# Reordering the turnovers between the sublayers of a two-layer diffusion trunk on one core

**Profile.** How to read it: one execution, slowest core, us unless ns; L and a number is a source line. 1 busy time by engine, 2 the same in 40 slices (tenths; PEclk the granted TensorE clock), 3 DMA queues, 4 the chain that set the end, 5 groups by cost and what they waited for, 6 DMA issues and landing times.

```text
span 1597.4 us, 26083 instructions
## 1 busy us (share of the span) xinstructions
PE 1543.8 (97%) x10631; PEld 1508.4 (94%) x10631; DVE 1085.6 (68%) x1975; ACT 688.0 (43%) x1202; POOL 50.3 (3%) x50
## 2 busy tenths in 40 slices
PE   5999999999989899999999999999999999999999
PEld 4999999989868889999999999999999989999999
DVE  5678889774679887878946788885553885344332
ACT  4433334464556574333334533334453265333333
POOL 2000000002102000000000000000000000000000
PEclk9999999999999999999999999999999999999999
DMA  9765656567321265655645455654453354443311
GB/s 326 249 201 169 199 184 224 185 218 217 94 89 55 79 199 165 204 185 179 201 149 193 159 176 192 197 189 161 142 182 126 106 181 137 132 133 125 104 62 39
DMA packets 255654, 259.77 MB, mean 163 GB/s; under 512 B 6625, under 2 KB 253842, under 8 KB 255538
## 3 DMA queue, kind: packets, MB, share of 16 engines
q1 hardware_dynamic: 250528, 253.25, 49.1%
q10 hardware_dynamic: 4114, 2.84, 0.6%
q0 software_dynamic: 896, 2.06, 0.5%
HBM read 255.50 MB, written 2.62 MB: 162 GB/s over the span
## 4 chain that ended last, share of the span: by engine, by line
PE 83%; DVE 9%; ACT 3%; issue 3%; POOL 1%; ACTq 0%; DMA 0%; DVEq 0%; POOLq 0%
PE bank L445 25%; PE bank L446 24%; PE bank L447 24%; DVE PARTS L1123 1%; DVE WL L414 1%; PE bank L467 1%; PE bank L1649 1%; ACT WH L400 1%; PE bank L469 1%; PE bank L468 1%; DVE X L1189 1%; DVE HL L1152 1%; DVE SUMS L1454 1%; POOL WL L414 1%; PE bank L1830 1%
## 5 line engine op out<-in xcount | busy, mean ns | idle before, releaser
L414 DVE TENSOR_TENSOR WL<-RAW,WH 128x1024 fp32r<-128x1024 f32 (+1 forms) x335 | 398.5, 1194 | 420.4 <-ACT WH L400 419.6
L400 ACT ACTIVATE WH<-RAW 128x1024 fp32r<-128x1024 f32 (+1 forms) x344 | 357.5, 1043 | 607.0 <-PE bank L447 593.3
L445 PE MATMUL bank<-HH,WH 128*128 128x384 f32 x1664 | 564.5, 339 | 7.9 <-DVE WL L414 3.5
L447 PE MATMUL bank<-HH,WL 128*128 128x384 f32 x1664 | 561.0, 337 | 0.0
L446 PE MATMUL bank<-HL,WH 128*128 128x384 f32 x1664 | 560.9, 337 | 0.0
L445 PEld LDWEIGHTS bank<-HH,WH 128*128 128x128 f32 x1664 | 314.7, 189 | 10.0 <-issue 3.9
L446 PEld LDWEIGHTS bank<-HL,WH 128*128 128x128 f32 x1664 | 314.5, 189 | 0.0
L447 PEld LDWEIGHTS bank<-HH,WL 128*128 128x128 f32 x1664 | 314.4, 189 | 0.0
L445 PE MATMUL bank<-AH,WH 128*128 128x384 f32 x704 | 237.4, 337 | 0.0
L447 PE MATMUL bank<-AH,WL 128*128 128x384 f32 x704 | 237.0, 337 | 0.0
L446 PE MATMUL bank<-AL,WH 128*128 128x384 f32 x704 | 237.0, 337 | 0.0
(11 more groups left out here) (249 smaller groups left out, 1465.0 us busy)
## 6 DMA issues: line engine op xcount, KB each, us to landing
RAW<-in_ffn_w_in SPq DMA_DIRECT2D x88, 1024.0 KB, 5.1
RAW<-in_mod_w SPq DMA_DIRECT2D x72, 1024.0 KB, 5.0
RAW<-in_ffn_w_out SPq DMA_DIRECT2D x32, 1024.0 KB, 5.1
RAW<-in_ab_w_in SPq DMA_DIRECT2D x16, 1024.0 KB, 6.4
RAW<-in_ffn_w_out SPq DMA_DIRECT2D x16, 768.0 KB, 4.5
RAW<-in_cv_w_in SPq DMA_DIRECT2D x12, 1024.0 KB, 5.2
RAW<-in_ab_w_out SPq DMA_DIRECT2D x4, 1024.0 KB, 5.1
RAW<-in_cv_w_out SPq DMA_DIRECT2D x4, 1024.0 KB, 5.2
```

The lines of the kernel that those rows point to most:

```text
L400: e.activation(WH[:, (2 * m + b) % 4, 0:nk, :], RAW[:, p, 0:nk, b * P:(b + 1) * P], ACT.Copy).then_inc(half_hi, 1)
L414: e.tensor_tensor(WL[:, k, 0:nk, :], RAW[:, p, 0:nk, b * P:(b + 1) * P], WH[:, k, 0:nk, :].bitcast(F32), ALU.subtract).then_inc(half_ready, 1)
L445: e.matmul(out, WH[:, k, kk, :], xh(kk), start=(first and kk == 0), stop=False)
L447: mm = e.matmul(out, WL[:, k, kk, :], xh(kk), start=False, stop=(last and kk == nk - 1))
```

**Starting point.**

| what | value |
|---|---|
| time, median of 3 (lowest, highest) | 1601.13 us (1598.25, 1602.56) |
| profiled execution, its own time | 1599.43 us |
| profiled execution, span | 1597.4 us |
| TensorE busy | 1543.8 us, 97% |
| VectorE busy | 1085.6 us, 68% |
| ScalarE busy | 688.0 us, 43% |
| granted TensorE clock, mean | 0.994 |
| first turnover: first matmul of the next four projections starts | 323.77 us |
| starts of three scaled tiles in a row (L1138, VectorE) | 327.20, 329.31, 331.43 us |
| one full tile on VectorE (L1145, two instructions) | 0.66 us |
| transposes with the identity (L1918, 56 records) | 10.8 us in all |

**Reference program.**

```python
def rmsnorm(x, g):
    xf = x.astype(jnp.float32)
    y = xf * lax.rsqrt(jnp.mean(xf * xf, axis=-1, keepdims=True) + EPS)
    return (y * g.astype(jnp.float32)).astype(x.dtype)

def adaln(cond, w, b):
    return (jax.nn.silu(cond) @ w + b)[:, None, :]

def pre_norm(x, mod, j, g):
    return rmsnorm(x, g) * (1 + mod_chunk(mod, 3 * j + 1)) + mod_chunk(mod, 3 * j)

def post_residual(x, out, mod, j, g, w):
    return x + w * mod_chunk(mod, 3 * j + 2) * rmsnorm(out, g)

def swiglu(h, w_in, w_out):
    gate, up = jnp.split(h @ w_in, 2, axis=-1)
    return (jax.nn.silu(gate) * up) @ w_out
...
# layer 0: ffn, HGRN2 and neighbourhood-attention mixer ("even"), ffn
# layer 1: ffn, short convolution mixer ("odd"), ffn
xs = post_residual(xs, swiglu(pre_norm(xs, mod_s, 0, norm_pre[l, 0]), ...), mod_s, 0, norm_post[l, 0], 0.5)
```

**Change tried.** The halves of the last three output slots of an ffn with summed groups go in another order: all of tile 6, then all of tile 7, and the splitting on ScalarE and VectorE and the freeing of ring slots follow that order. The early sums of those turnovers go ahead of the last half of tile 7. Sums are made in four strips of 32 tokens, and over 16 instead of 44 equal columns. The modulation group of a turnover is computed by one loop with all four slots at once (`mod_four`), in pieces between the sums and ahead of `first_four`; its turning to columns comes one projection later. The spreads are transposes. The small steps between sums and root use PSUM for one value; the scaled tile goes to bank 7 instead of two SBUF buffers, the first updated tile to bank 3; the full tiles are all made by ScalarE. In `pe_four` the high x high products of a step come first, then low x high, then high x low.

```diff
-SUM_COLS = 44
+SUM_COLS = 16
...
+LAST_THREE = 9
+
+
+def in_turn(st):
+
+    return st[:3] == "out" and int(st[-1]) in SUMMED
+
+
+def half_of(st, n, b):
+
+    return 2 * LAST_THREE + 3 * b + n - LAST_THREE if in_turn(st) and n >= LAST_THREE else 2 * n + b
+
+
+def slot_of(st, h):
+
+    if in_turn(st) and h >= 2 * LAST_THREE:
+        b, n = divmod(h - 2 * LAST_THREE, 3)
+        return LAST_THREE + n, b
+    return divmod(h, 2)
...
             H = 2 * stages[st]["m"]
             kh = [(H + b) % 4 for b in range(4)]
-            high_ready(order[0])
-            for b in range(4):
-                e.wait_ge(half_ready, H + b + 1)
-                e.matmul(outs[b], WH[:, kh[b], order[0], :], HH[:, order[0], :], start=True, stop=False)
-                e.matmul(outs[b], WL[:, kh[b], order[0], :], HH[:, order[0], :], start=False, stop=False)
-            ready(order[0])
-            for b in range(4):
-                e.matmul(outs[b], WH[:, kh[b], order[0], :], HL[:, order[0], :], start=False, stop=False)
-            yield
-            for kk in order[1:len(order) - tail]:
+            for kk in order[:len(order) - tail]:
+                first = kk == order[0]
+                high_ready(kk)
+                for b in range(4):
+                    if first:
+                        e.wait_ge(half_hi, H + b + 1)
+                    e.matmul(outs[b], WH[:, kh[b], kk, :], HH[:, kk, :], start=first, stop=False)
+                for b in range(4):
+                    if first:
+                        e.wait_ge(half_ready, H + b + 1)
+                    e.matmul(outs[b], WL[:, kh[b], kk, :], HH[:, kk, :], start=False, stop=False)
                 ready(kk)
                 for b in range(4):
-                    e.matmul(outs[b], WH[:, kh[b], kk, :], HH[:, kk, :], start=False, stop=False)
                     e.matmul(outs[b], WH[:, kh[b], kk, :], HL[:, kk, :], start=False, stop=False)
-                    e.matmul(outs[b], WL[:, kh[b], kk, :], HH[:, kk, :], start=False, stop=False)
                 yield
             for kk in order[len(order) - tail:]:
+                high_ready(kk)
                 ready(kk)
             for b in range(4):
                 for kk in order[len(order) - tail:]:
...
+            def h_source(s, d):
+
+                return cols3(bank[7]) if s else TT[:, d % 2, :]
+
+            def high_parts(s):
...
+                        a = act.activation(HH[:, d, t0:t1], h_source(s, d)[:, t0:t1], ACT.Identity,
                                            bias=MOD[:, 24 * s + d, g:g + 1], scale=CA[:, s, d, g:g + 1])
                     a.then_inc(h_hi, 1)
-                    if d >= first_full:
+                    if s:
                         act.wait_ge(h_ready, 8 * s + d - 1)
                         for g, (t0, t1) in enumerate(GROUPS):
-                            a = act.activation(TT[:, 2 + d % 2, t0:t1], TT[:, d % 2, t0:t1], ACT.Identity,
+                            a = act.activation(TT[:, 2 + d % 2, t0:t1], h_source(s, d)[:, t0:t1], ACT.Identity,
                                                bias=MOD[:, 24 * s + d, g:g + 1], scale=CA[:, s, d, g:g + 1])
                         a.then_inc(h_full, 1)
-                if SUBLAYERS[s][0] == "ffn":
...
-                out_tile(s, OUT, st, n, 0, 6)
+                if s not in SUMMED:
+                    out_tile(s, OUT, st, n, 0, 6)
                 nxt[0]()
                 tile_squares(s, st, n, 1, 7)
-                nxt[1]()
                 if s == 5:
+                    nxt[1]()
                     x_rows_out(0)
                     x_rows_out(1)
                     tile_scaled(s, OUT, 7)
...
                         x_rows_out(at)
                     return
                 root(sum_out(bank[0], 0), 0, (stat_done, 2 * s + 1))
+                nxt[1]()
+                root(STAT[:, 4, :], 5, (sum_step, 5 * (s + 1)))
                 act.wait_ge(xy_done, 8 * s + 8)
                 tile_scaled(s, OUT, 7)
-                root(STAT[:, 4, :], 5, (sum_step, 5 * (s + 1)))
-                high_parts(s + 1, 2)
-                mod_rows_out(between(s + 1))
+                high_parts(s + 1)
 
             def ffn(s):
                 f, st = SUBLAYERS[s][1], f"in{s}"
...
                                        ACT.Copy).then_inc(act_hi, 1)
                     if s in SUMMED and j in FOLD_IN:
...
-                if d >= 2:
-                    dve.wait_ge(h_hi, 8 * s + d - 1)
-                    dve.wait_ge(h_full, 8 * s + d - 1)
-                dve.tensor_tensor(TT[:, d % 2, :], X[:, d, :], cols3(bank[5]), ALU.mult).then_inc(h_scaled, 1)
+                if s and d == 0:
+                    dve.wait_ge(out_done, 4 + 8 * s)
+                elif s:
+                    dve.wait_ge(h_hi, 8 * s + d)
+                    dve.wait_ge(h_full, 8 * s + d)
+                elif d >= 2:
+                    dve.wait_ge(h_hi, d - 1)
+                    dve.wait_ge(h_full, d - 1)
+                dve.tensor_tensor(cols3(bank[7]) if s else TT[:, d % 2, :], X[:, d, :], cols3(bank[5]),
+                                  ALU.mult).then_inc(h_scaled, 1)
 
             def full(s, d):
                 dve.wait_ge(h_scaled, 8 * s + d + 1)
...
+            def scaled_y(OUT, d):
+
+                return OUT[:, d, :] if d else cols3(bank[3])
+
             def scale_y(s, OUT, d):
                 dve.wait_ge(row_bcast, 2 * s + 2)
                 dve.wait_ge(out_done, 4 + 8 * s + d + 1)
-                dve.tensor_tensor(OUT[:, d, :], OUT[:, d, :], cols3(bank[4]), ALU.mult).then_inc(y_scaled, 1)
+                dve.tensor_tensor(scaled_y(OUT, d), OUT[:, d, :], cols3(bank[4]), ALU.mult).then_inc(y_scaled, 1)
 
             def add_y(OUT, d, n):
                 dve.wait_ge(y_scaled, n)
-                dve.tensor_tensor(X[:, d, :], X[:, d, :], OUT[:, d, :], ALU.add).then_inc(x_new, 1)
+                dve.tensor_tensor(X[:, d, :], X[:, d, :], scaled_y(OUT, d), ALU.add).then_inc(x_new, 1)
...
-                r, a, q = STAT[:, 1, :], STAT[:, 2, :], STAT[:, 3, :]
+                r, a, q = STAT[:, 1, :], STAT[:, 2, :], bank[2][:, 0:TOKS]
                 dve.wait_ge(rstd_done, 2 * s + 2)
                 dve.wait_ge(stat_done, 2 * s + 2)
                 dve.tensor_tensor(a, sum_y2, r, ALU.mult).then_inc(sum_step, 1)
                 dve.wait_ge(sum_step, 5 * s + 1)
-                dve.scalar_tensor_tensor(a, sum_xy, 2.0, a, ALU.mult, ALU.add).then_inc(sum_step, 1)
+                dve.scalar_tensor_tensor(q, sum_xy, 2.0, a, ALU.mult, ALU.add).then_inc(sum_step, 1)
                 dve.wait_ge(sum_step, 5 * s + 2)
-                dve.tensor_tensor(q, a, r, ALU.mult).then_inc(sum_step, 1)
+                dve.tensor_tensor(q, q, r, ALU.mult).then_inc(sum_step, 1)
...
                 dve.wait_ge(row_bcast, 2 * s + 1)
                 dve.wait_ge(x_new, 8 * (s - 1) + 1)
                 scaled(s, 0)
-                dve.wait_ge(coef_ready, 3 * s + 2)
-                full(s, 0)
                 for d in range(1, KD):
                     scale_y(s - 1, OUT, d)
                     add_y(OUT, d, 8 * (s - 1) + d + 1)
                     dve.wait_ge(x_new, 8 * (s - 1) + d + 1)
                     scaled(s, d)
                     low(s, d - 1)
-                    if d == 1:
-                        full(s, d)
                 low(s, KD - 1)
                 dve.wait_ge(half_ready, 2 * stages[f"in{s}"]["m"] + 4)
 
...
+            def mod_four(st, steps):
+
+                g = first_group(st)
+                slots = [ring_at(st, n) for n in range(4)]
+                if steps[0] == 0:
+                    for earlier in range(g - 1, -1, -1):
+                        if MOD_BANK.get(earlier) == MOD_BANK[g]:
+                            pe.wait_ge(mod_cols, earlier + 1)
+                            break
+                    for p, uses in slots:
+                        pe.wait_ge(raw_landed[p], 16 * (uses + 1))
+                for kk in steps:
+                    for strip in range(4):
+                        mm = pe.matmul(bank[MOD_BANK[g]][32 * strip:32 * strip + 32, 0:256], COND[:, kk, :],
+                                       RAW[:, slots[strip][0], kk, :], start=(kk == 0), stop=(kk == KD - 1))
+                if steps[-1] == KD - 1:
+                    mm.then_inc(mod_used, 4)
+
...
             def sums(B, src, weights, columns, opens=False, closes=False):
 
                 for t in range(TOKS):
-                    mm = pe.matmul(B[:, columns(t)], src[:, t * P:(t + 1) * P], weights(t),
-                                   start=opens and t == 0, stop=closes and t == TOKS - 1)
+                    for strip in range(4):
+                        at = 32 * strip
+                        mm = pe.matmul(B[at:at + 32, columns(t)], src[:, t * P + at:t * P + at + 32], weights(t),
+                                       start=opens and t == 0, stop=closes and t == TOKS - 1)
                 return mm
 
             def spread(B, at):
 
```

(109 more changed lines are left out.)

41 lines of the change are left out of this document (12 added, 29 removed).

**After the run.** Change in run time: +0.67%.

| | before | changed |
|---|---|---|
| median | 1600.48 us | 1610.89 us |
| lowest to highest | 1598.25 to 1602.56 | 1608.59 to 1612.48 |
| span of the profiled execution | 1597.4 us | 1606.8 us |

The ratio is 1.0067 with a 95% interval of 1.0054 to 1.0079: 10.7 us slower.

A forecast was written before the change was run, and what follows sets the result against it. TensorE, 97% busy and nearly all in the projections, was taken to bound the kernel. Three turnovers at -0.3, two at -1.3 and the last sums at -0.5 gave about 4 us less: 1597 us, range 1589 to 1604.

The forecast's parts named there:

- Up to the first scaled tile: Turnover, ahead of the tile loop: first scaled tile after about 5.6 us instead of 6.2; about 1 us gained after mixers.
- nine sums: Early sums over ones, ahead of the last half tile after an ffn output: 2.10 us today, still 1.0 there.
- a spread: Spread in a turnover, made as a transpose: falls from 0.94 us to about 0.45.
- three steps of the modulation: Modulation steps of four 256-column strips, after the second sums behind an ffn's last half tile: 1.4 us, about 0.46 a step.
- The two sums in between: Sums in the chain behind an ffn's last half tile, before and after one modulation step: 0.5 and 0.3 us.
- this cost of 1.0: Early sums moved ahead of the last half tile of an ffn output: still cost 1.0 us there.
- With one bank 2.2 us a tile: Tile loop pacing the four projections: scaling 0.55 and two ScalarE pairs of 0.73, 2.2 us a tile; 0.7 gained.
- Turning the modulation later: Modulation turned later than today: puts 0.35 us of PE work outside a gap it filled.
- The way to slower: Tile loop: ScalarE takes 0.98 a pair from PSUM too, cycle 2.75 us, about 1613 us; slower overall had chance 0.16.
- The 16 us: Tile loop in the slower case: seven tiles in five turnovers add some 16 us net.

**Why the prediction was wrong.**

The prediction was 1597 us, 4 us faster. The kernel took 1610.89 us against 1600.48 before, 10.7 us slower by the ratio 1.0067. Three parts of the change, the single PSUM bank of the scaled tiles, the later turning of the modulation and the table load inside the tile loop, cost 19.8 us together, and the rest of it gains 9.1.

**Main cause.** The change keeps the scaled tile in one PSUM bank instead of two SBUF buffers, which ties VectorE and ScalarE into one chain: write, two reads, next write. A round of the tile loop takes 2.45 us instead of 2.11, in five turnovers, and the four projections that follow the tiles end 8.8 us later, counted from the first scaled tile. With two buffers put back and nothing else, the kernel took 1600.14 us against 1598.89 for the kernel before, 9.9 us less than the change by the ratios; the bank (with the full tiles on ScalarE) put alone into the kernel before made it 8.0 us slower. The waits belong to any single buffer, since the next tile overwrites what ScalarE still reads. The Trainium skill, page "PSUM — Partial Sum Buffer", section "PSUM bank collisions raise a hardware error", says besides that two engines may not be in one bank and the same partitions at once, reads included. The kernel keeps to that: each write starts 0.14 us behind the end of ScalarE's second read (328.09 to 328.23), and no run here shows a collision.

Point by point:

- **Up to the first scaled tile: 5.6 us instead of 6.2 behind an ffn, about 1 us gained behind a mixer: right in direction, sizes off.** It came at 4.8 instead of 6.0 to 6.4 us behind an ffn and 6.8 instead of 7.3 behind a mixer. In five turnovers this gave 5.0 us. The prices were near: nine sums 0.80 us (1.0 forecast), a spread 0.54 (0.45), three steps of the modulation 1.53 (1.4). The two sums in between held TensorE for only 0.21 and 0.19 us from their start to that of the next work, where 0.5 and 0.3 were forecast. Behind an ffn the early sums, now inside the sublayer, take about 0.9 us of the gain back. The forecast set this cost of 1.0 against a gain of 0.6 and counted nothing, where its own terms leave a loss of 0.4; measured, 0.3 to 0.6 us is left as a gain.
- **With one bank 2.2 us a tile, so 0.7 us gained a turnover: the step that failed.** Two full tiles of 0.66 us leave VectorE, and seven rounds of 2.2 instead of 2.12 us were to take 0.6 of that back. The step did name the chain of one write and two ScalarE pairs, but priced a pair at 0.73 us, from a copy with a scale out of PSUM. The pair of this loop applies a bias as well and took 0.91 us from PSUM against 0.98 from SBUF. The round is then 0.60 from the write to the first pair, 0.80 to the second, 0.91 for it and 0.14 to the next write: 2.45. Seven rounds so cost 2.3 us instead of 0.6, and with two buffers the rest of the change gained 0.9 us here instead of 1.3 (20.3 us from the first scaled tile to the end of the four projections, against 21.2 before). The gain of 0.7 became a loss of 1.35 in the turnovers without a table load.
- **The table load was not in the sum at all.** The diff moves it from behind the loop to behind the fourth tile. It adds 0.69 us in each of three turnovers, and 1.06 with two buffers (both from the traces; the load was not moved back alone). The Trainium skill, page "ScalarE: Activation LUTs", section "What ACT_TABLE_LOAD costs", gives 1283 ns for the load and about 1380 ns more for a drain; the trace agrees with the load, 1.28 us, and shows no drain here: ScalarE's next activation starts 0.01 us behind it, and the hole between tiles is 1.41 us. Where they differ, the measurement decides.
- **Turning the modulation later puts 0.35 us of work outside a gap: right in sign, too small.** It cost 1.6 us in an ffn sublayer, since ScalarE copies the rows only behind its work for a pair of projections, and TensorE, which takes its instructions in order, stood 0.96 us for them. With the turning put back alone the kernel took 1607.09 us against 1598.89, 3.4 us less than the change by the ratios; in the traces the three ffn sublayers gave 5.1 us back.
- **The way to slower was named, with the right cause and a chance of 0.16 for a slower kernel.** It put the round at 2.75 us and the time at 1613 us. That this is near 1611 is luck in part: the round lay between the two guesses, and the late turning and the table load brought the rest. The 16 us were also added to 1597, which already held the 0.7 us a turnover as a gain; by its own terms the time would have been about 1616.
- **What the change was made of otherwise is sound.** With the two buffers, the early turning and the table load behind the loop put back, and the strips, the transposed spreads, the one modulation loop, the early sums, the full tiles on ScalarE and the orders of the halves and of the products kept, the kernel took 1590.89 us, 0.57% less than the kernel before (0.37 to 0.77%). Which of these gives how much was not tried.

**What to carry to other kernels.**

A buffer that one engine writes and another reads twice is priced by its round: with one buffer the durations and the handovers added up (2.45 us), with two the slower engine alone set the pace (2.12). Compare that sum with the pace of the loop as it is, to a tenth of a microsecond times the tiles, and take the durations from the same form of instruction (bias, scale, type), not from a similar one. Work that sits in another wait costs nothing there, as the turning did; before moving it, look at what the engine that feeds it does at the new place, and at whether a table load moves into a loop with it.

**What was not expected of the hardware.**

TensorE's granted clock behind the same hole of 3.0 us in the second mixer differed from kernel to kernel. It was 0.52 over 3.5 us in the kernel before, 0.50 over 6.0 us with the turning put back, and 1.00 in the changed kernel; at the lower of the two levels (1.2 GHz) a matmul of 384 columns went by in 0.32 us instead of 0.17. 6.0 us at half the pace are some 3 us lost (an estimate), between traces of kernels that do the same work there, as much as one part of this change is worth. What decides it these runs do not settle.

An activation with scale and bias on the two pieces of a tile took 0.91 us from PSUM and 0.98 from SBUF, and the copy with a scale alone 0.71 from PSUM.
